# Forget-gate halves ahead of the last token tile, weight folds in the bank ring, sample products moved, last tile ended in 768 and 256 columns, last group's keys turned by DMA, w_up requested later

**Trace summary.** The page is one execution under the profiler, slowest core; times in us unless marked ns, Lnnn a source line. Parts: engine busy times, 40 slices in busy tenths (PEclk is TensorE's granted clock), DMA queues, the critical chain, the costliest instruction groups (busy, mean ns, idle before and its releaser), DMA issues.

```text
span 896.0 us, 14443 instructions; the slowest of 8 cores (891.9 to 896.1 us)
## 1 busy us (share of the span) xinstructions
PE 861.0 (96%) x4776; PEld 417.9 (47%) x4776; DVE 420.7 (47%) x711; ACT 327.8 (37%) x576; POOL 210.9 (24%) x285
## 2 busy tenths in 40 slices
PE   3989899999999999999999999999999999999996
PEld 2647554454444444454444444444444444444443
DVE  4676338676667557673554213332133322344232
ACT  3567325463645545441243302332123321233311
POOL 5155220654154542634200100001000010000200
PEclk9999999999999999999999999999999999999999
DMA  9999925455374725996899612002132001300001
GB/s 181 175 181 206 190 78 193 114 124 153 110 173 102 171 78 169 213 175 120 152 204 228 115 58 101 18 1 74 48 101 66 1 25 48 118 1 1 21 30 47
DMA packets 84691, 97.72 MB, mean 109 GB/s; under 512 B 39677, under 2 KB 56701, under 8 KB 84604
## 3 DMA queue, kind: packets, MB, share of 16 engines
q1 hardware_dynamic: 69132, 66.10, 26.1%
q0 software_dynamic: 15280, 30.41, 22.0%
q10 hardware_dynamic: 208, 0.30, 0.2%
HBM read 92.34 MB, written 26.11 MB: 132 GB/s over the span
## 4 chain that ended last, share of the span: by engine, by line
PE 88%; DMA 3%; DVE 3%; issue 2%; ACT 2%; POOL 1%; DVEq 0%; POOLq 0%; ACTq 0%; SPq 0%
PE ps L856 25%; PE ps L909 25%; PE ps L414 15%; PE ps L550 6%; PE ps L471 5%; DMA arena<-arena 3%; PE ps L494 3%; PE ps L509 2%; PE ps L411 1%; PE ps L433 1%; PE ps L412 1%; DMA arena<-xp 1%; DVE arena L1398 1%; PE ps L588 0%; DVE arena L1547 0%
## 5 line engine op out<-in xcount | busy, mean ns | idle before, releaser
L856 PE MATMUL ps<-arena 128*128 128x512 bf16 x1024 | 222.0, 379 | 0.0
L909 PE MATMUL ps<-arena 128*128 128x512 bf16 x1024 | 221.8, 379 | 0.0
L909 PEld LDWEIGHTS ps<-arena 128*128 128x128 bf16 x1024 | 100.0, 98 | 121.2 <-issue 0.4
L856 PEld LDWEIGHTS ps<-arena 128*128 128x128 bf16 x1024 | 99.9, 98 | 121.1 <-issue 0.9
L414 PE MATMUL ps<-arena 128*128 128x512 bf16 x672 | 154.3, 379 | 0.1
L1741 DVE TENSOR_TENSOR arena<-arena 128x512 bf16<-128x512 f32 x128 | 88.4, 692 | 119.9 <-ACT arena L1285 119.7
L1285 ACT ACTIVATE arena<-ps 128x512 f32<-128x512 f32 x128 | 76.4, 597 | 143.8 <-PE ps L856 140.1
L1867 POOL TENSOR_SCALAR arena<-arena 128x1 f32<-128x1 f32 (+2 forms) x67 | 15.2, 227 | 441.1 <-ACT arena L1298 404.7
L1298 ACT ACTIVATE arena<-arena 128x1024 bf16<-128x1024 f32 (+2 forms) x35 | 36.1, 1031 | 192.6 <-DVE arena L1768 172.0
L414 PEld LDWEIGHTS ps<-arena 128*128 128x128 bf16 x672 | 63.7, 97 | 73.9 <-issue 1.0
L1768 DVE SCALAR_TENSOR_TENSOR arena<-ps,arena 128x1024 f32<-128x1024 f32 x15 | 19.3, 1284 | 118.5 <-PE ps L909 118.5
(11 more groups left out here) (167 smaller groups left out, 845.3 us busy)
## 6 DMA issues: line engine op xcount, KB each, us to landing
arena<-xp SPq DMA_DIRECT2D x32, 512.0 KB, 5.5
arena<-w_in POOLq DMA_DIRECT2D x8, 1024.0 KB, 25.1
x1d<-arena SPq DMA_DIRECT2D x16, 512.0 KB, 4.2
arena<-w_up POOLq DMA_DIRECT2D x8, 1024.0 KB, 15.7
arena<-x1d SPq DMA_DIRECT2D x16, 512.0 KB, 4.6
y_p<-arena SPq DMA_DIRECT2D x15, 512.0 KB, 2.9
h2d<-arena SPq DMA_DIRECT2D x16, 256.0 KB, 2.8
arena<-sth SPq DMA_DIRECT2D x16, 256.0 KB, 4.3
```

The source lines that it names most:

```text
L856: i = h.matmul(ps[:, b, :], lhsT=W[:, k, c:c + 128], rhs=h23[:, k, 0:512] if g == 3 else h2[:, k, :], start=(k == 0), stop=(k == 7))
L909: i = h.matmul(ps[0:rows, b + half, :], lhsT=aT[:, f, 128 * t:128 * t + rows], rhs=wdn[f][:, half * 512:(half + 1) * 512], start=(f == 0), ...
```

**Timings so far.**

- time, median of 3 runs: 899.72 us (the lowest 899.12)
- the profiled execution: 897.77 us, span of its slowest core 896.0 us
- span of the eight cores: 891.9 to 896.1 us
- TensorE matmul busy: 861.0 us, 96% of the span
- VectorE, ScalarE, GpSimd busy: 420.7, 327.8, 210.9 us
- TensorE share of the chain that ended last: 88%
- up and down products (L856, L909), 1024 matmuls each: 222.0 and 221.8 us
- their weight loads, of 128x128 (they overlap the matmuls): 98 ns each

**Computes.**

```python
h = rmsnorm(x);  u, q, f, i, og, ga, gb = split(h @ w_in)
# branch A: trailing means over 2/4/8/16 tokens on four channel groups, minus the token
ya = ((pool_mix(u) @ w_pool) * pool_scale) @ w_a
# branch B: gated linear recurrence, 4 heads of 128 x 128 state
f = lb + (1 - lb) * sigmoid(f);  k = 1 - f
S_t = diag(f_t) S_{t-1} + outer(k_t, i_t);  o_t = S_t^T silu(q_t)
yb = (rmsnorm_per_head(o) * silu(og)) @ w_b
x = x + (sigmoid(ga) * ya + sigmoid(gb) * yb) @ w_out
x = x + square(relu(rmsnorm(x) @ w_up)) @ w_down
y = rmsnorm(x)
```

**Modification.** The parts, in the order of the diff: the keys of group 3 are turned by DMA as those of groups 1 and 2, not by TensorE; in the first forget gates, the transposes of token tile 3 come after two units of the first half; the four `fold_wa` products take banks from the ring and the last comes one unit later; the samples' pooling sums are multiplied with the history as the moving operand and then turned; the samples' `sample_o` products each stand one place later; the last token tile's down product is done in 768 and 256 columns rather than 512 and 512, and its last scaling and store are split between two engines; ScalarE makes small copies for the samples that VectorE made; in group 0 `x_n(1, 3)` on ScalarE and `hT_scale` on VectorE come two units later; the w_up requests come later in group 3.

```diff
-            return k + 2 if k < 4 else k - 6
+            return k + 2
...
             return 4 <= k < 12
+        def keys_by_dma(k):
+            return k >= 4
...
                         if half == 0 and m == 2:
+                            xt(0, 3)
                             h.wait_ge(S["f2_in"], 16)
...
                 h.wait_ge(S["kt"], ci(g, 3))
-                if not by_dma(k):
+                if not keys_by_dma(k):
                     h.wait_ge(S["ktT"], kti(k) - 1)
...
-                if k == 0:
-                    h.wait_ge(*banks.freed[4])
-                if k == 1:
-                    h.wait_ge(S["fold"], 4)
+                if k < 2:
+                    h.wait_ge(*banks.freed[4 + k])
                 if k >= 2:
...
                 c = 32 + 128 * t
-                if by_dma(k):
+                if keys_by_dma(k):
                     h.wait_ge(S["kA_in"], 64 * g)
...
                 h.wait_ge(S["Tst"], k + 1)
-                if k == 0:
-                    h.wait_ge(S["foldA"], 4)
                 if k == 8:
...
             def sample_pool():
-                b, free = banks.one("spool", S["plS"], 4)
+                b, free = banks.one("spool", S["plc"], 1)
                 for f in free:
...
                     for j in range(2):
-                        i = h.matmul(ps[:, b, gg * 16 + j * 8:gg * 16 + j * 8 + 8], lhsT=stp_sb[0:120, j, gg * 128:(gg + 1) * 128], rhs=psel[0:120, gg, :], start=True, stop=True)
+                        i = h.matmul(ps[lane(gg), b, j * 128:j * 128 + 128], lhsT=pk[0:120, 256:288], rhs=stp_sb[0:120, j, gg * 128:(gg + 1) * 128], start=True, stop=True)
                 i.then_inc(S["pool_mm"], 1)
+            def sample_pool_turned():
+                b, free = banks.one("spoolT", S["plS"], 4)
+                for f in free:
+                    h.wait_ge(*f)
+                h.wait_ge(S["plc"], 1)
+                for j in range(2):
+                    i = h.transpose(out=ps[:, b, j * 128:j * 128 + 128], in_=plc[:, j * 128:j * 128 + 128], identity=ident_f)
+                i.then_inc(S["pool_mm"], 1)
             def fold_wa(gg):
                 if gg == 0:
...
                 for half in range(2):
-                    if gg == 0 and half == 0:
-                        h.wait_ge(*banks.freed[5])
-                    if gg == 0 and half == 1:
-                        h.wait_ge(S["Tst"], 1)
-                    if gg > 0:
-                        h.wait_ge(S["foldA" if half else "fold"], gg)
-                    h.matmul(ps[:, 5 + half, :], lhsT=wpb[:, gg * 128:(gg + 1) * 128], rhs=wa[:, gg, half * 512:(half + 1) * 512], start=True, stop=True).then_inc(S["fold_mm"], 1)
+                    b, free = banks.one(("fold", gg, half), S["foldA" if half else "fold"], gg + 1)
+                    for f in free:
+                        h.wait_ge(*f)
+                    h.matmul(ps[:, b, :], lhsT=wpb[:, gg * 128:(gg + 1) * 128], rhs=wa[:, gg, half * 512:(half + 1) * 512], start=True, stop=True).then_inc(S["fold_mm"], 1)
...
                     og_unit(0, -1)
-                    fold_wa(3)
                 r_o(g, 0)
                 ga_unit(g, 0)
+                if g == 0:
+                    fold_wa(3)
                 r_a(g, 1)
...
                 r_o(g, 1)
+                if g == 0:
+                    sample_pool_turned()
                 ga_unit(g, 2)
...
                 yb_unit(g, 0)
-                if st is not None:
-                    sample_o(st)
                 gb_unit(g, 2)
...
                     sample_pv(st + 2)
+                    sample_o(st)
                 yb_unit(g, 1)
+                gb_unit(g, 3)
                 if st is not None:
                     sample_o(st + 1)
-                gb_unit(g, 3)
                 yb_unit(g, 2)
-                if st is not None:
-                    sample_o(st + 2)
                 gb_unit(g, 4)
...
                     sample_pv(st + 4)
+                    sample_o(st + 2)
                 yb_unit(g, 3)
...
                 yb_unit(g, 4)
+                gb_unit(g, 6)
                 if st is not None:
                     sample_o(st + 4)
-                gb_unit(g, 6)
                 yb_unit(g, 5)
-                if st is not None:
-                    sample_o(st + 5)
                 gb_unit(g, 7)
...
                     sample_pv(st + 6)
+                    sample_o(st + 5)
                 yb_unit(g, 6)
...
-            for t in (0, 1, -1, 2, 3):
+            for t in (0, 1, -1, 2):
                 xt(0, t)
...
                     return
-                parts = ((0, 1),) if n < 16 else ((0,), (1,))
-                for part in parts:
+                if n == 16:
+                    for part in (((4, 0, 512), (5, 512, 256)), ((6, 768, 256),)):
+                        if part[0][0] == 6:
+                            h.wait_ge(S["d_x"], 16)
+                        for f in range(32):
+                            for b, c, w in part:
+                                i = h.matmul(ps[:, b, 0:w], lhsT=aT[:, f, 128 * t:128 * t + 128], rhs=wdn[f][:, c:c + w], start=(f == 0), stop=(f == 31))
+                        i.then_inc(S["down_mm"], 1)
+                    return
+                for part in ((0, 1),):
                     for f in range(32):
                         if n == 0 and f in WDN0:
-                            h.wait_ge(Swdn[WDN0.index(f)], 16)
+                            h.wait_ge(*Swdn[WDN0.index(f)])
                         if first:
...
                 b = banks.home["u", g, m]
+                if g == 0:
+                    h.activation(out=u_s[:, m, :], in_=ps[:, b, 0:16], func=AF.Copy).then_inc(S["us_"], 1)
                 h.activation(out=halves(g, uext[m][:, d0(g):544]), in_=wide(g, b), func=AF.Copy).then_inc(S["uext"], 1)
...
                 b = banks.home["q", g, m]
+                if g == 0:
+                    h.activation(out=sq[:, m, :], in_=ps[:, b, 0:16], func=AF.Silu)
                 h.activation(out=halves(g, q32[m][:, d0(g):544]), in_=wide(g, b), func=AF.Silu).then_inc(S["q32"], 1)
...
                 h.wait_ge(S["fold_mm"], 2 * gg + 2)
-                h.activation(out=wa[:, gg, 512:1024], in_=ps[:, 6, :], func=AF.Copy).then_inc(S["foldA"], 1)
+                h.activation(out=wa[:, gg, 512:1024], in_=ps[:, banks.home["fold", gg, 1], :], func=AF.Copy).then_inc(S["foldA"], 1)
...
                     og_ev(0, -1)
-                    fold_ev(3)
...
                 ga_ev(g, 0)
+                if g == 0:
+                    fold_ev(3)
                 ktT_ev(k + 1)
...
                 gb_ev(g, 2)
-                if g == 0:
-                    x_n(1, 3)
                 if st is not None:
...
                 gb_ev(g, 4)
+                if g == 0:
+                    x_n(1, 3)
                 if st is not None:
...
                         h.wait_ge(S["d_x"], 17 + half)
-                        square_of(128, xr[3][:, half * 512:(half + 1) * 512], sqj[:, 0:512], (27, 30)[half], "d_sq2")
+                        c, w = ((0, 768), (768, 256))[half]
+                        square_of(128, xr[3][:, c:c + w], sqj[:, c:c + w], (27, 30)[half], "d_sq2")
                         squares[0] = (S["d_sq2"], 17 + half)
+                    h.wait_ge(S["d_r2"], 17)
+                    h.wait_ge(S["dsum"], 11)
+                    h.activation(out=rtl[:, 512:1024], in_=rtl[:, 512:1024], func=AF.Copy, scale=st[:, 29:30]).then_inc(S["d_yA"], 1)
+                    h.wait_ge(S["d_yA"], 1)
+                    h.dma_start(out=y_p[1920:2048, 512:1024], in_=rtl[:, 512:1024]).then_inc(Sy[3], 16)
...
+            def pool_copy():
+                h.wait_ge(S["pool_mm"], 1)
+                h.tensor_copy(out=plc, in_=ps[:, banks.home["spool"], 0:256]).then_inc(S["plc"], 1)
             def sample_pool():
-                h.wait_ge(S["pool_mm"], 1)
+                h.wait_ge(S["pool_mm"], 2)
                 h.wait_ge(S["us_"], 4)
+                sums = ps[:, banks.home["spoolT"], 0:256].rearrange("p (j n) -> p j n", j=2)
                 for gg, w in enumerate(WINDOWS):
-                    h.scalar_tensor_tensor(out=pool_s[:, gg, :], in0=u_s[:, gg, :], scalar=1.0 / w - 1.0, in1=ps[:, banks.home["spool"], gg * 16:gg * 16 + 16], op0=ALU.mult, op1=ALU.add).then_inc(S["plS"], 1)
+                    u2, o2 = (a[:, gg, :].rearrange("p (j t) -> p j t", j=2) for a in (u_s, pool_s))
+                    h.scalar_tensor_tensor(out=o2, in0=u2, scalar=1.0 / w - 1.0, in1=sums[:, :, 40 * gg:40 * gg + 8], op0=ALU.mult, op1=ALU.add).then_inc(S["plS"], 1)
...
                 h.wait_ge(S["fold_mm"], 2 * gg + 1)
-                h.tensor_copy(out=wa[:, gg, 0:512], in_=ps[:, 5, :]).then_inc(S["fold"], 1)
+                h.tensor_copy(out=wa[:, gg, 0:512], in_=ps[:, banks.home["fold", gg, 0], :]).then_inc(S["fold"], 1)
...
                         sample_kv(st + 2 + m)
-                    if g < 3 and m in (3, 4):
```

(75 more changed lines are left out.)

**After the run.** Slower: a run takes 0.88% more time than it did.

The changed kernel takes 908.0 us (median; 907.08 to 909.79). Its ratio to the kernel before is 1.0088, with a 95% interval of 1.0076 to 1.01. It is 8 us slower, where 6 us of gain had been forecast. The profiled execution took 908.37 us, the span of its slowest core is 906.8 us.

What follows compares the result with a forecast made beforehand. TensorE was taken as the bound, busy 861 of 896 us; savings of 0.7, 2, 2.3, 1.5, 1 and 0.3 less costs of 0.8 and 0.5 gave 6.5 us, 899.7 to 893.2; predicted 893.5 us, range 889 to 899.5.

Steps and rivals of the forecast that it cites:

- The other side that was named: Late x_n(1, 3) and scaling delay group 1's first gates 4 us, key DMA transposes the last recurrence 5 us: 902 us.
- Start, 0.7 us: In the start, part of the first gates fills the 0.7 us that tile 3's transposes wait for ScalarE.
- folds, 0.3 us: The folds taking banks from the ring were to save perhaps 0.3 us.
- gb evictions, 2 us: Group 0's evictions on ScalarE hold up TensorE 3.1 us; x_n(1, 3) two units later was to save 2 us.
- Samples' products, 2.3 us: They wait 3.3 us for ScalarE's casts; standing one place later was to save 2.3 us.
- Keys, 1.5 us: Group 3's 16 key transposes leave TensorE, in a stretch where it never waits, saving 1.5 us.
- Turned pooling sums, 0.5 us of cost: Turning the samples' pooling sums was to add about 0.5 us.
- End, 1 us: After the last matmul, residual and square on 256 columns and last scaling and store on two queues: 1 us less.
- 0.8 us for the narrower matmuls: Last tile's down product: 64 of 96 matmuls with fewer columns, against weight loads of 98 ns, cost 0.8 us.

**Why the prediction was wrong.**

**The main cause.** The kernel became slower because its up-projection weights (w_up) are requested later. The first request moved from 352 to 381 us, the DMA engines fell to a share of 0.40 and 0.62 between 370 and 390 us (1.10 and 1.08 before), and by 440 us GpSimd's queue, which carries the weights, had moved 8.33 MB rather than 9.44. That backlog pushed the last piece of the down weights from 503.2 to 513.8 us. The down product then waits for it, 7.8 us on the slowest core, and runs some 2 us longer at the lower clock. With the requests back at their old places, all else as changed, the kernel took 899.0 us (0.9976 of the kernel before, run alongside it); the kernel before with the later requests alone took 909.4 us (1.011); the change as a whole took 908.0 us (1.0088). With the keys turned by TensorE again and the requests late, it still took 907.0 us.

**The step that failed.** The prediction added up small savings and costs of TensorE to a gain of 6.5 us, and this sum had no term for the moved requests. It counted TensorE's waits of the kernel before, and there was none for weights, so it took weights as free. What it did not work out is how much later they might have come. On the slowest core of the trace before, the last piece of down weights landed at 503.2 us, and TensorE reached it after 48 matmuls of 0.217 us, at 494.6 + 10.4 = 505.0 us: a slack of 1.8 us (0.8 to 4.3 us on the eight cores). Besides, the DMA engines had air from 410 to 430 us (shares of 0.40 and 0.56), in which a delay can be made up. The first four requests were moved by 17 to 29 us, and that was more than both could take. With all four asked for from 372.6 us on, the first two some 20 us later than before, the kernel took 899.3 us (0.9974) and waited at most 1.3 us for the weights: that much the air took up.

**The other side that was named.** The prediction's way to a slower kernel, of 902 us, was that the key transposes beside w_up's loads would hold up the recurrence by 5 us, and that group 1's first gates would wait 4 us. The recurrence was not held up: with the keys by DMA, the stretch between the output projections of groups 2 and 3 is 91.4 us, against 92.1 us before (mean of the cores), and with TensorE turning the keys again the wait for w_down was still 6.3 us. Group 1's first gates do wait, 2.3 us. The 902 us were nearer to the measured 908.0 than the 893.5 us that were predicted, but that was luck: the wait behind them was another.

**The gains, one by one.** Without the late requests the rest of the change is worth 0.24% (2.2 us; 0.07 to 0.41%), not 6.5 us, so the gains were counted too high as well. In what follows, early requests means the changed kernel with the requests back at their old places. The profiled executions do not show even the 2.2 us (the slowest core's span is 896.1 us before and 897.5 us with early requests), so the parts are told by waits and stretches; they do not add up to 2.2 us, and where those come from stays open.

- *Start, 0.7 us, and folds, 0.3 us: gained and given back.* The first state update (L616, in the kernel before L610) begins at 62.7 us, 4.5 us earlier than before (67.2 us), in part because the last fold now stands behind it. Then ScalarE, which works in order, stands at the square of group 1's rows, whose load has not landed:

```profile
67.07 0.63 ACT L1086 ACTIVATE arena<-ps 128x512 bf16<-128x512 bf16 x1
71.02 1.06 ACT L957 ACTIVATE arena<-arena 128x1024 bf16<-128x1024 f32 x1 [3.33 <-DMA arena<-xp]
...
72.14 0.61 ACT L1063 ACTIVATE arena<-ps 128x544 bf16<-128x544 f32 x1
```

  This is the changed kernel's ScalarE around 70 us. The gate eviction (L1063) comes behind it, and TensorE idles 3.1 us. The stretch from 74 to 78 us then has a granted clock of 0.60 and 0.54, so the idle time costs more than its length:

```profile
74.00:76.00 2.00, 2.00 (x19) 1.68 (x17) 1.29 (x2) 0.65 (x2) 0.02 (x1) 0.60 1.05 258
76.00:78.00 2.00, 2.00 (x11) 1.34 (x10) 1.98 (x6) 0.98 (x1) 1.03 (x1) 0.54 1.03 239
...
126.00:128.00 2.00, 2.00 (x6) 0.76 (x5) 0.00 (x0) 0.24 (x1) 0.41 (x1) 0.50 0.00 0
```

  The kernel before came to the same square at 71.0 us and found its rows there, without a wait. With early requests and the square moved two places on, TensorE's wait behind it is at most 0.2 us on any core, and the output projection of group 0 begins at 129.8 us rather than 132.0 (130.4 before; means of the cores). The kernel's time did not follow: 898.2 us (0.9975).
- *gb evictions, 2 us: traded.* TensorE's wait for them fell from 3.1 to 1.2 us, and a wait of 2.3 us for VectorE's scaling of group 1's rows (L1397), which the change put later, took its place, with a lower clock behind it (the last line above, 0.50, which is 1.2 GHz). With early requests and both put back at their old places the kernel took 898.8 us (0.9979), against 899.0 us (0.9976) with early requests alone.
- *Samples' products, 2.3 us: traded.* Their wait for the casts fell from 3.3 to 0.4 us, but gate products of groups 1 and 2 now wait 3.0 us for VectorE's yb product (L1535, in the kernel with early requests). From the output projection of group 0 to that of group 2 it is 199.37 us before and 199.35 us with early requests (mean of the cores).
- *Keys, 1.5 us: about half, in the trace alone.* Group 3's stretch is 0.7 us shorter (92.1 to 91.4 us), and 92.1 us again with TensorE turning the keys. The time does not show it: with the requests late, the kernel took 907.0 us with the keys on TensorE and 908.0 us by DMA, and the intervals overlap.
- *Turned pooling sums, 0.5 us of cost: none.* Their 16 matmuls took 1.85 us before; now these take 0.67 us and the two transposes 0.63 us, the latter at the lower clock.
- *End, 1 us less 0.8 us for the narrower matmuls: little.* From the first down matmul to the end of the span it is 401.5 us on core 0 before (494.6 to 896.1 us) and 401.5 us with early requests (496.0 to 897.5 us). On five other cores it is 401.1 to 401.2 us with early requests, against 401.5 to 401.6, so up to 0.4 us were gained there; the last two wait for w_down again. In the changed kernel the 96 matmuls of the last tile take 13.9 us on the chain (64 of 512 columns at 0.217 us are 13.9 us), so the 0.8 us of cost was not there, and of the 1 us of gain less than half came. The chain at the end of the changed kernel (the last tile's products, its residual, its square, its last scaling; the lines between are left out):

```profile
886.58 13.91 PE ps L920 x96
...
900.58 0.50 DVE arena L1862
...
901.21 0.52 ACT arena L1324 x2
...
902.92 0.72 ACT arena L1369
```

  Residual and square are 0.50 and 0.52 us, against 0.76 and 0.63 us before, on 512 columns; from the last matmul's end to the end of the span it is 6.3 us, against 6.8 us before.

The Trainium skill, page "DMA: Bandwidth & Descriptors", section "Issuing engines are not separate DMA queues", says that transfers started by SyncE, ScalarE or GpSimd run on the same 16 DMA engines and interleave. The trace agrees: from 440 to 500 us of the changed kernel GpSimd's queue moves 6.69 MB and SyncE's 5.23 MB, with 78% and 27% of the 16 engines' time, and the DMA share is 1.02 to 1.08 in every slice of 10 us.

**What to carry to other kernels.**

A load on which no engine waits is not free to move. From the trace, take the landing of the last load in its queue and the time at which that is first needed, here 1.8 us apart, and the idle time of the DMA engines in between, here from 410 to 430 us; a delay that is more than both is paid for. Count the backlog in the bytes of that queue: the DMA share of all queues together looked made up here (12 of 14 us) while the weights were still 1.1 MB behind. A request of prefetched weights belongs where its engine reaches it as soon as the place is free; behind other work on an in-order engine it leaves the DMA engines idle. A product that starts earlier meets the loads of the next stage earlier too, as ScalarE's square did here, and may gain nothing.

**What the runs showed of the hardware that was not expected.**

Idle times of TensorE can cost more than their length: in the changed kernel's slowest core the granted clock was 0.60 and 0.54 from 74 to 78 us, right after 3.1 us without work, and 0.63 and 0.69 from 510 to 520 us, at the end of the 7.8 us and behind them, with single matmuls at 631 ns for 379. It is not so every time: after the wait of 2.3 us ahead of group 1's gates it was 0.50 on that core, and 1.00 on the slowest core with the square moved, from 120 to 130 us. Narrower matmuls cost nothing here: 32 x (512 + 256) and 32 x 256 columns took 13.9 us, the same as 64 x 512, although each of the 96 has its own weight load. DMA engines at a share of 1.0 to 1.1 moved 151 to 187 GB/s in the stretches of weight loads (380 to 400 us before, 390 to 430 us after), so a load of 1.05 MB more or less in the queue moves what stands behind it by some 6 us (an estimate, 1.05 MB at 170 GB/s). Beside SyncE's transfers it is more: from 440 to 500 us GpSimd's queue moved 6.69 MB, which makes 9.4 us for such a load.
